# Expert rows stored by token in a mixture-of-experts kernel: indexed stores, plain loads at the end, and a shared last add

## The chip, the cores and the metric

The kernel runs on one core of one Trainium2 chip. The metric is the time of one execution on the device in microseconds (us). Three executions of the kernel before gave a median of 1539.25 us (1538.47 to 1542.8).

## What is computed

One step of a one-layer encoder for 512 prompt tokens and 32 sample tokens, 1024 wide, in float32: a mixing stage (attention and a gated recurrence), a layer of 32 experts of which each token uses four, and a last normalisation. The change concerns the experts and what follows them:

```
logits = h @ w_router + b_router
top_v, top_e = top_k(logits, 4);  gates = softmax(top_v)      # 544 tokens x 4
expert(x) = ((clip(up) + 1) * gate * sigmoid(1.702 * gate)) @ w_down[e] + b_down[e]
            where gate, up = x @ w_gate_up[e] + b_gate_up[e]  # w_gate_up 1024 x 2048, w_down 1024 x 1024
moe[token] = sum over its 4 experts of gates * expert(h[token])
x = x + gt2 * moe
y = rms_norm(x, g_final) * (1 + scale_final) + shift_final
```

So there are 544 x 4 = 2176 pairs of a token and an expert. Counted from the reference's inputs, one expert has 97 tokens and the others 91 to 41.

## The kernel before

**Names.** PE is the matrix engine, DVE the vector engine, ACT the activation engine, POOL is GpSimd, SP issues transfers. Tokens are taken in five tiles: four of 128 prompt tokens and the sample tile of 32 (`SAMPLE`, number 4). `ORDER` puts the sample tile first.

**Front.** The weights of the mixing stage stream through a ring while PE, DVE, ACT and POOL work. At step `xT` POOL also clears 57 spare groups of `ys_dram` (L1501, L1502), because the end may read them.

**Routing.** DVE ranks every pair inside its expert. Each expert has a fixed number of groups of 32 slots (`GROUPS`): 22 experts with three groups, then the largest with four, then nine with two, 88 groups or 2816 slots in all, and 57 spare groups for overflow, of which these inputs use none. The first two places are fixed to experts 0 and 1, since their weights are loaded before the routing is known. The other experts are sorted by their tokens. At step `table` PE multiplies one-hot matrices (L1902) so that each slot of each group gets four times its token's number, and DVE adds the quarter of the row that a partition handles (L1311, `tab`). An empty slot gets token 0.

**Expert loop.** For each expert SP loads `w_gate_up` in four pieces of 2 MB (`gu_even`, `gu_odd`, two buffers of 8 MB) and `w_down` in two (`down_w`, one buffer of 4 MB); a piece is issued when PE has done with the piece that it overwrites (L561, L565). POOL gathers the tokens of the next expert, 128 quarter rows of 1 KB for a group (`gather`, L1603). PE multiplies by `w_gate_up` (L1913), DVE and ACT make the activation (`gated`, L1334 to L1346, with a buffer `gu_s` and `es` for each group), PE multiplies by `w_down` (L1920), DVE adds the bias into `ysb` (`rows_out`, L1349), and POOL stores a group as one block of 32 rows at its slots in `ys_dram` (`store_rows`, L1609). All transfers share the same 16 DMA engines.

**End.** ACT issues the loads that the end needs (L868 to L872), makes the gates into diagonal matrices (L876), waits until all rows are stored, and notes `experts_done`. POOL then gathers for each tile four times 128 rows of 4 KB, one gather for each of a token's four experts, by the slot kept in `ys_row` (L1644). PE adds three of the four rows with their gates (L1978: three diagonal matrices times two halves of 512 columns, each recorded as two matmuls), DVE adds the fourth and the residual (`combine`, L1436 to L1439), ACT takes the sum of squares, DVE normalises (`last_norm`, L1446 to L1451), and SP stores the tile (L639). Each wait is written by hand. On DVE `combine` of the next tile stands ahead of `last_norm` of this one. Ahead of the end PE runs 45 filler matmuls (`fill`, L1662).

## Time and profile before

| what | value |
|---|---|
| median of three executions | 1539.25 us |
| the profiled execution | 1545.88 us |
| its span, first to last instruction | 1544.2 us |
| PE busy | 1395.2 us, 90% of the span |
| DVE, ACT, POOL busy | 680.1, 193.0, 274.1 us |
| mean granted TensorE clock, as a share of full speed | 0.957 |
| transferred | 513.81 MB, mean 333 GB/s |
| chain of waits: PE, DMA, DVE | 62%, 28%, 5% |

The profiled execution is 6.63 us above the median and the span is 1.68 us shorter than it. A share of busy time is an average over the front (to about 474 us), the expert loop (to about 1473 us) and the end, which have different limits, so what a step is worth is read from the stage in which it stands. The chain of waits is followed back from the last instruction; it names at each moment what the end was waiting for. A busy PE isn't a PE at its peak.

### The profile page before, as it was taken

The page shows a single profiled execution, that of the slowest core. Times are in us where ns is not written, and L with a number is a line of the kernel's source. Part 1 is how long each engine was busy: PE and PEld are TensorE (multiplying, and loading weights), DVE is VectorE, ACT ScalarE, POOL GpSimd, SP SyncE. Part 2 cuts the span into 40 slices and gives each one's busy share as a digit, 9 for nine tenths or more (in the row PEclk, how much of TensorE's full clock was granted, in tenths as well). Part 3 has the DMA queues.
Part 4 walks back from the last instruction along what each step waited for, and adds up shares of the span by engine and source line. Part 5 has one row for each costly group of instructions (what it writes and reads, how often), then busy time and mean ns, then how long its engine had stood idle before and what let it go on. Part 6 is the DMA issues. An engine that isn't in the chain of part 4 may idle for free.

```text
span 1544.2 us, 36106 instructions
## 1 busy us (share of the span) xinstructions
PE 1395.2 (90%) x15086; PEld 675.5 (44%) x15086; DVE 680.1 (44%) x1606; ACT 193.0 (13%) x452; POOL 274.1 (18%) x405
## 2 busy tenths in 40 slices
PE   4997999997999999999999999999999986787774
PEld 3754646774484433443344333343333432232241
DVE  1797793454363333543353333443333523222328
ACT  2313344452110000000000000000000000000011
POOL 0263022203001211112111211112111110011040
PEclk9998999999989999999999999999999998789987
DMA  9951117918386999999999999999999999999683
GB/s 337 258 169 55 55 55 274 349 43 311 122 353 241 382 417 418 421 421 419 419 418 421 420 420 418 420 421 419 419 417 420 390 420 421 422 424 421 261 285 134
DMA packets 86843, 513.81 MB, mean 333 GB/s; under 512 B 19826, under 2 KB 25240, under 8 KB 62200
## 3 DMA queue, kind: packets, MB, share of 16 engines
q1 hardware_dynamic: 58900, 455.59, 72.3%
q0 software_dynamic: 25232, 50.19, 10.0%
q10 hardware_dynamic: 2644, 7.10, 1.4%
q8 instruction: 47, 0.77, 0.2%
q14 instruction: 20, 0.16, 0.0%
HBM read 486.01 MB, written 26.70 MB: 332 GB/s over the span
## 4 chain that ended last, share of the span: by engine, by line
PE 62%; DMA 28%; DVE 5%; issue 2%; ACT 1%; POOL 1%; SPq 0%; DVEq 0%; POOLq 0%; ACTq 0%
DMA down_w<-in_w_down 25%; PE psum L1913 21%; PE psum L1920 19%; PE psum L1708 7%; PE psum L1868 3%; PE psum L1716 2%; PE psum L1687 2%; DMA front_ring<-in_w_mod 2%; PE psum L1845 1%; DMA work<-in_w_router 1%; PE psum L1815 1%; PE psum L1978 1%; DMA ys_dram<-expert_work 1%; PE psum L1656 1%; PE psum L1806 0%
## 5 line engine op out<-in xcount | busy, mean ns | idle before, releaser
L1920 PE MATMUL psum<-down_w,expert_work 128*32 128x256 f32 x5632 | 331.2, 394 | 64.7 <-DMA down_w<-in_w_down 61.1
L1913 PE MATMUL psum<-gu_even,expert_work 128*32 128x512 f32 x2880 | 312.0, 592 | 1.6 <-DVE expert_work L1329 1.6
L1913 PE MATMUL psum<-gu_odd,expert_work 128*32 128x512 f32 x2752 | 298.2, 592 | 0.0
L1920 PEld LDWEIGHTS psum<-down_w,expert_work 128*32 128x32 f32 x5632 | 185.1, 113 | 222.8 <-DMA down_w<-in_w_down 79.3
L1334 DVE TENSOR_TENSOR expert_work<-psum,expert_work 128x512 f32<-128x512 f32 x88 | 58.5, 664 | 454.1 <-PE psum L1913 454.1
L1609 POOL DMA_DIRECT2D ys_dram<-expert_work x88 | 63.9, 726 | 800.3 <-DVE expert_work L1349 763.4
L1913 PEld LDWEIGHTS psum<-gu_even,expert_work 128*32 128x32 f32 x2880 | 94.3, 110 | 209.5 <-issue 206.9
L1913 PEld LDWEIGHTS psum<-gu_odd,expert_work 128*32 128x32 f32 x2752 | 90.4, 110 | 198.1 <-issue 195.4
L854 ACT ACTIVATE expert_work<-expert_work 128x256 f32<-128x256 f32 x88 | 36.7, 417 | 962.5 <-DVE expert_work L1336 962.5
L1708 PE MATMUL psum<-front_ring,work 128*128 128x512 f32 (+2 forms) x320 | 115.3, 520 | 0.0
L1349 DVE TENSOR_TENSOR expert_work<-psum,expert_work 128x256 f32<-128x256 f32 x88 | 34.9, 411 | 153.6 <-PE psum L1920 153.6
L1603 POOL DMA_INDIRECT expert_work<-h_dram,keep x90 | 89.3, 992 | 46.5 <-POOL keep L1599 24.7
L1708 PEld LDWEIGHTS psum<-front_ring,work 128*128 128x128 f32 x320 | 60.3, 190 | 52.4 <-issue 45.1
L1346 DVE STREAM_TRANSPOSE expert_work<-expert_work 128x256 f32<-128x256 f32 x88 | 57.1, 649 | 3.0
L1868 PE MATMUL psum<-front_ring,work 128*128 128x512 f32 x128 | 57.3, 607 | 0.0
L1329 DVE STREAM_TRANSPOSE expert_work<-expert_work 128x768 f32<-128x768 f32 (+2 forms) x33 | 47.3, 1434 | 6.7 <-DMA expert_work<-h_dram,keep 6.7
L1662 PE MATMUL psum<-keep 128*128 128x128 f32 x280 | 36.9, 296 | 5.3 <-issue 4.6
L1342 DVE TENSOR_TENSOR expert_work<-expert_work 128x256 f32<-128x256 f32 x88 | 37.4, 425 | 4.7
L1344 DVE TENSOR_TENSOR expert_work<-expert_work 128x256 f32<-128x256 f32 x88 | 37.4, 425 | 3.0
L1687 PE MATMUL psum<-front_ring,raw_ring 128*32 128x128 f32 x1024 | 37.8, 306 | 0.9 <-issue 0.9
L1662 PEld LDWEIGHTS psum<-keep 128*128 128x128 f32 x280 | 35.6, 210 | 6.3 <-issue 5.3
L1868 PEld LDWEIGHTS psum<-front_ring,work 128*128 128x128 f32 x128 | 24.6, 195 | 29.8 <-issue 29.8
(365 smaller groups left out, 1144.7 us busy)
## 6 DMA issues: line engine op xcount, KB each, us to landing
gu_even<-in_w_gate_up SPq DMA_DIRECT2D x64, 2048.0 KB, 22.1
down_w<-in_w_down SPq DMA_DIRECT2D x64, 2048.0 KB, 19.3
gu_odd<-in_w_gate_up SPq DMA_DIRECT2D x64, 2048.0 KB, 22.8
front_ring<-in_w_mod SPq DMA_DIRECT2D x12, 2048.0 KB, 8.9
ys_dram<-expert_work POOLq DMA_DIRECT2D x88, 128.0 KB, 14.1
front_ring<-in_w_in SPq DMA_DIRECT2D x4, 2048.0 KB, 10.7
front_ring<-in_w_mod_final SPq DMA_DIRECT2D x4, 2048.0 KB, 11.1
ys_dram<-raw_ring POOLq DMA_DIRECT2D x1, 7296.0 KB, 42.6
```

The costliest lines, as they stand in the source:

```text
L1329: v.transpose(xgT[par][:, 0:groups].rearrange("p g k n -> p (g k) n"), xg[:, 0:groups * QW].rearrange("p (g f k) -> p g k f", g=groups, k= ...
L1334: v.tensor_tensor(gu_s[g_], psum[:, g_, :], bias_b[:, 0:2 * QW], ALU.add).then_inc(gu_added, 1)
L1342: v.tensor_tensor(gate, gate, es[g_], ALU.mult).then_inc(gu_added, 1)
L1346: v.transpose(actT[g_], up.rearrange("p (f k) -> p k f", k=KD)).then_inc(actT_ready, 1)
L1603: g.indirect_dma_start(xg[:, g_ * QW:(g_ + 1) * QW], None, h_quarters, bass.IndirectOffsetOnAxis(idx_now[:, g_:g_ + 1], 0)).then_inc(gathe ...
L1609: pool.dma_start(ys_dram[bass.ds(n * GT, GT), :].rearrange("t (u n) -> u t n", u=QUARTERS), ysb[par][g_]).then_inc(ys_stored[par], 16)
L1662: mm(dst[:, 0:P], lhsT=ident, rhs=before, start=True, stop=True)
L1687: last = mm(bank(j)[32 * q:32 * q + 32, 0:P], lhsT=c_wide[:, 32 * k:32 * k + 32], rhs=w[:, k, q * P:(q + 1) * P], start=False, stop=(k == ...
L1708: last = mm(bank(j)[0:R, 0:n], lhsT=hT[:, k, tok], rhs=w[:, k, 0:n], start=(k == 0), stop=(k == KD - 1))
L1868: last = mm(bank(j, n)[0:R, :], lhsT=catT[:, k, tok], rhs=w[:, k, :], start=(k == 0), stop=(k == KD - 1))
L1913: last = mm(psum[GT * u:GT * u + GT, g_, :], lhsT=xT[:, g_, k, :], rhs=w[:, :, u * QW:(u + 1) * QW], start=(k == 0), stop=(k == KD - 1))
L1920: last = mm(down_sum(g_)[GT * u:GT * u + GT, :], lhsT=actT[g_][:, k, :], rhs=dn_slot(c)[:, k % 4, u * QW:(u + 1) * QW], start=(k == 0), st ...
```

## The change

**Stores.** `ys_dram` is now laid out by token: row 4 x token + k is the token's k-th expert. `pair_no` replaces `tok4`, so the table holds 1 + 4 x token + k and 0 for an empty slot. DVE makes from it two tables of quarter-row numbers, `tab` for the gathers and `tab_out` for the stores; an empty slot becomes a number beyond the tensor. Gathers and stores are both indexed transfers that leave out numbers beyond a bound. `tab_out` is copied to `out_now` before an expert's stores. The clearing of `ys_dram` is gone.

**Buffers.** `tab` moves from `keep` into the experts' area, and `gu_s` and `es` have one buffer instead of four, so that DVE waits for its own last transpose before the next group (`actT_ready`). The slots that a gather leaves out keep what lay there; `xg` is cleared once.

**End.** SP loads each tile with one plain transfer of 16 KB for each token. PE adds all four rows (four diagonal matrices). DVE multiplies the sum by its row straight from PSUM and adds the residual. The last add (`row[1]`) of the four prompt tiles moves from DVE to POOL, and the sample tile goes last.

```diff
-        ys_dram = dram("ys_dram", [NG * GT, D])
+        ys_dram = dram("ys_dram", [NTOK * TOPE, D])
...
-        gu_s = [ex.take(2 * QW) for _ in range(GMAX)]
-        es = [ex.take(QW) for _ in range(GMAX)]
+        gu_s, es = ex.take(2 * QW), ex.take(QW)
...
SP
-            for n, t in enumerate(ORDER):
+            sp.wait_ge(experts_done, 1)
+            for t in range(T):
+                rows = ys_dram[TOPE * TOK[t]:TOPE * (TOK[t] + ROWS[t]), :]
+                sp.dma_start(yg[t][0:ROWS[t], :], rows.rearrange("(p k) n -> p (k n)", k=TOPE)).then_inc(fin_y[t], 16)
+            for t in range(T):
                 R = ROWS[t]
-                sp.wait_ge(f_out, n + 1)
+                if t < T - 1:
+                    sp.wait_ge(f_out, t + 1)
+                else:
+                    sp.wait_ge(f_last, 1)
...
ACT
-            for t in ORDER:
-                for k in range(1, TOPE):
+            for t in range(T):
+                for k in range(TOPE):
...
DVE
                 elif kind == "table":
+                    for x, n in ((x2_stored[0], 3), (x2_stored[1], 2), (h2_stored[0], 3), (h2_stored[1], 2)):
+                        dve.wait_ge(x, 16 * n)
+                    v.memset(xg, 0.0).then_inc(xg_clear, 1)
+                    order(v.memset(tab[:, NG:TABW], 0))
                     filled(dve, j)
-                    order(v.memset(tab[:, NG:TABW], 0))
-                    v.tensor_scalar(tab[:, 0:NG], bank(j)[:, 0:NG], quart, None, ALU.add).then_inc(done, 1)
+                    order(v.tensor_scalar(tab_out, bank(j)[:, 0:NG], float(QUARTERS), quart_less, ALU.mult, ALU.add))
+                    order(v.tensor_scalar(tab_out, tab_out, NO_ROW, None, ALU.bitwise_and))
+                    order(v.tensor_scalar(tab[:, 0:NG], tab_out, 4, 2, ALU.logical_shift_right, ALU.logical_shift_left))
+                    v.tensor_scalar(tab[:, 0:NG], tab[:, 0:NG], quart, None, ALU.add).then_inc(done, 1)
...
             def gated(n, g_):
+                if not (isinstance(n, int) and n == 0):
+                    dve.wait_ge(actT_ready, n)
...
-                dve.wait_ge(fin_y[t], 16 * TOPE)
-                order(v.scalar_tensor_tensor(out=o, in0=o, scalar=gates[0:R, TOPE * n:TOPE * n + 1], in1=group(n)[0:R, :],
-                                             op0=ALU.mult, op1=ALU.add))
-                order(v.tensor_tensor(o, o, row[0][0:R, :], ALU.mult))
+                order(v.tensor_tensor(o, group(t)[0:R, :], row[0][0:R, :], ALU.mult))
                 v.tensor_tensor(x2, x2, o, ALU.add).then_inc(f_made, 1)
...
-                v.tensor_tensor(o, o, row[1][0:R, :], ALU.add).then_inc(f_out, 1)
+                if t < T - 1:
+                    note(dve, f_normed)
+                else:
+                    v.tensor_tensor(o, o, row[1][0:R, :], ALU.add).then_inc(f_last, 1)
...
POOL
-                    order(g.memset(zeros, 0.0))
-                    pool.dma_start(ys_dram[NB * GT:NG * GT, :].rearrange("(b p) n -> p b n", p=GT),
-                                   zeros.unsqueeze(1).to_broadcast([GT, NOV, D])).then_inc(ys_cleared, 16)
...
                     g.indirect_dma_start(xg[:, g_ * QW:(g_ + 1) * QW], None, h_quarters,
-                                         bass.IndirectOffsetOnAxis(idx_now[:, g_:g_ + 1], 0)).then_inc(gathered, 16)
+                                         bass.IndirectOffsetOnAxis(idx_now[:, g_:g_ + 1], 0),
+                                         bounds_check=QUARTERS * NTOK - 1, oob_is_err=False).then_inc(gathered, 16)
...
-            def store_rows(n, g_, par):
+            def store_rows(b, n, groups, par):
                 pool.wait_ge(ys_ready, n + 2)
-                settle()
-                pool.dma_start(ys_dram[bass.ds(n * GT, GT), :].rearrange("t (u n) -> u t n", u=QUARTERS),
-                               ysb[par][g_]).then_inc(ys_stored[par], 16)
+                g.tensor_copy(out_now[par][:, 0:groups], tab_out[:, bass.ds(n, groups)]).then_inc(out_copied, 1)
+                pool.wait_ge(out_copied, b + 1)
+                for g_ in range(groups):
+                    if g_ > 0:
+                        pool.wait_ge(ys_ready, n + (g_ + 2))
+                    settle()
+                    g.indirect_dma_start(ys_quarters, bass.IndirectOffsetOnAxis(out_now[par][:, g_:g_ + 1], 0), ysb[par][g_], None,
+                                         bounds_check=QUARTERS * TOPE * NTOK - 1, oob_is_err=False).then_inc(ys_stored[par], 16)
...
-            pool.wait_ge(experts_done, 1)
-            for n, t in enumerate(ORDER):
-                R = ROWS[t]
-                for k in (1, 2, 3, 0):
-                    c = TOPE * n + k
-                    g.indirect_dma_start(yg[t][0:R, k * D:(k + 1) * D], None, ys_dram,
-                                         bass.IndirectOffsetOnAxis(ys_row[0:R, c:c + 1], 0)).then_inc(fin_y[t], 16)
+            for t in range(T - 1):
+                o = yg[t][0:ROWS[t], 0:D]
+                pool.wait_ge(f_normed, t + 1)
+                g.tensor_tensor(o, o, fP[1][0:ROWS[t], :], ALU.add).then_inc(f_out, 1)
...
PE
-            pe.wait_ge(experts_done, 1)
...
-                    for k in range(1, TOPE):
+                    for k in range(TOPE):
```

How the instructions stand on three engines, where the prediction speaks of them. Names: `final_work` is the area of the end (`yg`, `xf`, the rows and the diagonal matrices), `keep` the area of constants and small tables, `expert_work` that of the expert loop.

POOL behind the expert loop, before (the last rows; L1609 is the overflow loop's store):

```order
L1609 DMA ys_dram<-expert_work 4x32x256
L1634 REGISTER_ALU
L1634 COMPARE_AND_BRANCH
L1633 UNCONDITIONAL_BRANCH
L1644 DMA final_work<-ys_dram,keep 32x1024 x4
L1644 DMA final_work<-ys_dram,keep 128x1024 x16
```

and the same place in the changed kernel:

```order
L1620 COPY keep<-expert_work 128x1
L1626 DMA ys_dram<-expert_work,keep 8704x256
L1651 REGISTER_ALU
L1651 COMPARE_AND_BRANCH
L1650 UNCONDITIONAL_BRANCH
L1659 TENSOR_TENSOR final_work<-final_work 128x1024 x4
```

Twenty gathers have left POOL's queue, four adds of 128 x 1024 have come, and a store has become an indexed transfer with a copy of its numbers ahead of it. SP's last rows in the changed kernel, where before only the five `out` transfers stood:

```order
L574 DMA expert_work<-in_b_down 4x256
L630 REGISTER_ALU
L630 COMPARE_AND_BRANCH
L629 UNCONDITIONAL_BRANCH
L641 DMA final_work<-ys_dram 128x4096 x4
L641 DMA final_work<-ys_dram 32x4096
L649 DMA out<-final_work 128x1024 x4
L649 DMA out<-final_work 32x1024
```

The five loads stand directly behind the wait for `experts_done`, and the sample tile has moved to the end. DVE at step `table`, in the changed kernel (before there were a MEMSET of 128x4 and one TENSOR_SCALAR out of PSUM between the same neighbours):

```order
L1315 TENSOR_SCALAR keep<-keep 128x1
L1319 MEMSET expert_work 128x1024
L1320 MEMSET expert_work 128x4
L1322 TENSOR_SCALAR expert_work<-psum,keep 128x145
L1323 TENSOR_SCALAR expert_work<-expert_work 128x145
L1324 TENSOR_SCALAR expert_work<-expert_work 128x145
L1325 TENSOR_SCALAR expert_work<-expert_work,keep 128x145
L1328 CAST keep<-psum 1x57
```

The two MEMSETs stand ahead of the wait for PE, the four TENSOR_SCALARs behind it.

## Rows read from the trace of the kernel before

**Rows 1.** The page, 40 equal slices of the span: what the DMA engines moved, GB/s.

```profile
GB/s 337 258 169 55 55 55 274 349 43 311 122 353 241 382 417 418 421 421 419 419 418 421 420 420 418 420 421 419 419 417 420 390 420 421 422 424 421 261 285 134
```

**Rows 2.** Windows: busy us (instructions) of PE, PEld, DVE, ACT, POOL; PEclk, DMA share, GB/s.

```profile
785.00:1137.00 352.00, 343.69 (x4224) 135.41 (x4216) 136.14 (x297) 13.75 (x33) 58.59 (x77) 1.00 1.01 419
1262.00:1419.00 157.00, 119.51 (x1292) 43.34 (x1288) 43.79 (x96) 4.16 (x10) 18.45 (x25) 0.85 1.01 422
1497.00:1505.00 8.00, 6.10 (x8) 2.71 (x9) 3.18 (x3) 2.43 (x3) 6.25 (x6) 0.53 1.01 402
```

**Rows 3.** The chain that ended last, expert loop: start us, us, what.

```profile
536.35 20.60 PE psum L1913 x192
...
567.43 20.60 PE psum L1913 x192
...
785.24 23.33 DMA down_w<-in_w_down
...
1137.68 23.07 DMA down_w<-in_w_down
...
1169.63 27.47 PE psum L1913 x256
...
1262.39 26.41 DMA down_w<-in_w_down
...
1418.82 25.69 DMA down_w<-in_w_down
```

**Rows 4.** Waits of PE, 36 to 150 us: us in total, times, longest.

```profile
PE psum L1751 <- ACT work L724: 6.7, 4, 2.0
...
PE psum L1743 <- issue: 1.1, 1, 1.1
```

**Rows 5.** Timeline of DVE: the table, and one operation of the expert loop.

```profile
464.79 0.37 DVE L1311 TENSOR_SCALAR keep<-psum,keep 128x145 int32<-128x145 f32 x1
...
1463.28 0.29 DVE L1339 TENSOR_SCALAR expert_work<-expert_work 128x256 f32<-128x256 f32 x1
```

**Rows 6.** The chain that ended last, end of the kernel.

```profile
1474.79 8.04 DMA ys_dram<-expert_work
...
1498.90 8.18 PE psum L1978 x12
...
1529.68 1.28 DVE final_work L1436
...
1530.99 1.24 DVE final_work L1438
...
1533.47 0.07 DVE keep L1446
...
1534.77 1.30 DVE final_work L1449
...
1539.93 1.23 DVE final_work L1451
```

**Rows 7.** Timeline of PE: the filler matmuls, and two weight loads of L1978.

```profile
1480.23 9.04 PE L1662 MATMUL psum<-keep 128*128 128x128 f32 x64 [4.58 <-issue]
...
1505.62 0.19 PEld L1978 LDWEIGHTS psum<-final_work 128*128 128x128 f32 x1 [0.24 <-issue]
...
1506.05 0.19 PEld L1978 LDWEIGHTS psum<-final_work 128*128 128x128 f32 x1 [0.24 <-issue]
```

**Rows 8.** DMA issues, 441 to 465 us and from 1465: KB each, median us to landing.

```profile
gu_odd<-in_w_gate_up SPq DMA_DIRECT2D x4, 2048.0 KB, 13.8
...
out<-final_work SPq DMA_DIRECT2D x1, 128.0 KB, 2.0
```

**Rows 9.** Timeline, about 226 us: an operation of DVE and one of POOL side by side.

```profile
226.39 2.35 DVE L1107 TENSOR_TENSOR work<-work,raw_ring 128x1088 f32<-128x1088 f32 x1
...
226.26 1.33 POOL L1532 TENSOR_TENSOR raw_ring<-raw_ring,work 128x512 f32<-128x512 f32 x1
```

**Rows 10.** The page, DMA queues: packets, MB, share of 16 engines' span.

```profile
q0 software_dynamic: 25232, 50.19, 10.0%
```

More of the change, by code:

```diff
@@ L51 @@
 TABW = NG + GMAX
+NO_ROW = (1 << 20) - 1
 AHEAD = 2
@@ L240, in build @@
         idx_now = keep.take(GMAX).bitcast(I32)
+        out_now = [keep.take(GMAX).bitcast(I32) for _ in range(2)]
         by_place = keep.take(NE).bitcast(I32)
@@ L360, in build @@
         brow, bias_b = ex.take(3 * QW), ex.take(3 * QW)
+        assert ex.at <= EX_TABLES and (2 * GUC + DNC) * SLOT + EX_TABLES >= RAW + FRONT_RING * SLOT + op.at
+        tables = Carver(ex_t, EX_WORDS)
+        tables.at = EX_TABLES
+        tab, tab_out = tables.take(TABW).bitcast(I32), tables.take(NG).bitcast(I32)
         fi = Carver(fin_t, FIN_WORDS)
@@ L890, in _ @@
             note(act_e, experts_done)
-            for n, t in enumerate(ORDER):
-                R = ROWS[t]
+            for t in range(T):
+                n, R = t, ROWS[t]
                 act_e.wait_ge(f_made, n + 1)
@@ L1450, in last_norm @@
                                              op0=ALU.mult, op1=ALU.mult))
-                v.tensor_tensor(o, o, row[1][0:R, :], ALU.add).then_inc(f_out, 1)
-            combine(0, ORDER[0])
-            for n, t in enumerate(ORDER):
-                if n + 1 < T:
-                    combine(n + 1, ORDER[n + 1])
-                last_norm(n, t)
+                if t < T - 1:
+                    note(dve, f_normed)
+                else:
+                    v.tensor_tensor(o, o, row[1][0:R, :], ALU.add).then_inc(f_last, 1)
+            combine(0)
+            for t in range(T):
+                if t + 1 < T:
+                    combine(t + 1)
+                last_norm(t)
         @block.gpsimd
@@ L1481, in _ @@
                 order(g.memset(quart[GT * q:GT * q + GT, :], float(q)))
+                order(g.memset(quart_less[GT * q:GT * q + GT, :], float(q - QUARTERS)))
             note(pool, consts)
@@ L1618, in expert_pool @@
                 gather(n + groups, groups_next, b + 1)
-                for g_ in range(groups):
-                    store_rows(n + g_, g_, par)
+                store_rows(b, n, groups, par)
             with pool.Fori(0, WIDE // 2 - 1) as p_:
```

86 lines of the change are left out of this document (39 added, 47 removed).

## Prediction, made before the changed kernel was run

> **What bounds the kernel now.** I read the page first. Its slices show a plateau: from slice 14 to slice 36 the DMA engines move 417 to 424 GB/s with one dip [rows 1]. That is the expert loop. Windows inside it say which engine goes with the plateau: from 785 to 1137 us PE is busy 343.69 of 352 us while the DMA share is 1.01 and the rate 419, and from 1262 to 1419 PE is busy only 119.51 of 157 us at 422 GB/s [rows 2]. So in the second stretch the transfers bind, and in the first PE and the transfers are nearly even. The chain settles the first: early experts follow one another at PE's pace, 567.43 - 536.35 = 31.08 us; from 785.24 on the chain goes through the load of `w_down`, 23 us each time, and the period is (1137.68 - 785.24) / 11 = 32.04 us for three groups and (1418.82 - 1262.39) / 5 = 31.29 us for two [rows 3]. The transfers were behind from the start; a lead of loaded buffers hid it for ten experts. The front is bound by PE and by waits among the engines, the end by a serial chain: last store, loads, PE, then DVE tile after tile [rows 6].
>
> **The change, part by part.**
>
> *Skipped slots.* There are 88 x 32 = 2816 slots and 2176 pairs, so 640 slots go empty. Each costs 4 KB to gather and 4 KB to store: 640 x 8192 B = 5.24 MB, at 419 GB/s [rows 2] 12.5 us. That is the price if only bytes count. The periods give another: a three-group expert moves 256 more pieces of 1 KB than a two-group one (32 slots, eight pieces each) and takes 32.04 - 31.29 = 0.75 us longer [rows 3], 2.93 ns a piece, and 640 x 8 = 5120 pieces make 15.0 us. PE sets a floor: expert 22, the largest, started at 1169.63, and 20 periods of 31.08 us from 536.35 would have brought it to 1157.95, so no more than 11.7 us can be won ahead of it [rows 3]. Of the 640 empty slots, 522 lie ahead of it (22 x 96 slots, 1590 pairs) and 118 behind. By bytes that is 10.2 + 2.3 us, under the floor; by pieces 12.2 is cut to 11.7, plus 2.8, 14.5 us. The low end is 0, if a skipped slot costs what a copied one does; nothing in this trace shows a skip. I take **-12.5 us**, since the rate was measured over the whole loop and the price by pieces is a difference of two near periods. The Trainium skill, in "DMA: Bandwidth & Descriptors", Specifications, gives a core about 358 GB/s from HBM; by it the bytes would be worth 14.6 us. The plateau of 417 to 424 GB/s contradicts it, and the trace decides.
>
> *The table.* Three more operations of 128 x 145 stand between PE's table and the first gather. One of 128 x 256 takes 0.29 us, the one out of PSUM 0.37 [rows 5]; three are 0.9 to 1.1 us, less the small MEMSET of about 0.1 that moves ahead of the wait: **+0.8 us**. DMA is idle there, since both buffers are full until PE uses them, so the delay moves the whole loop. The clearing of `xg` stands ahead of the wait for PE and is hidden by it; uncovered, it would cost about one 1024-wide operation, 1.2 us [rows 6].
>
> *The clearing of `ys_dram`.* 7.3 MB less are written in the front. PE's waits there name ACT and once the issue, 1.1 us, and no DMA [rows 4]: 0, at best -1.1 us.
>
> *Single `gu_s` and `es`, longer POOL work.* DVE waits for its own last transpose, which in order it has all but finished. DVE is busy 136.14 of 352 us and POOL 58.59 [rows 2]; even twice POOL's time stays under half, and in both stretches the experts wait for PE or DMA. 0. If PE waited for DVE after all, the small lead of the early experts would pay for it first.
>
> *The end.* The last store lands at 1474.79 + 8.04 = 1482.83 [rows 6]. An indexed store takes POOL a little longer to issue; I charge 0.3 us. SP then issues the five loads. Four back-to-back loads of 2 MB have a median landing of 13.8 us [rows 8]; at 5.0 us each (2.1 MB at 419 GB/s) the first lands after 13.8 - 1.5 x 5.0 = 6.3 us, so at about 1489.4 with SP's start. PE's fillers end at 1480.23 + 9.04 = 1489.27 [rows 7]: PE has hardly a gap. A tile is now 8 matmuls, two records each, 0.43 us apart [rows 7], 6.88 us; loads come every 5.0 us, so **PE sets the pace**: 5 x 6.88 = 34.4, the last sum at S = 1523.8. DVE needs 1.28 + 1.24 + 1.30 + 1.30 = 5.1 us for a tile [rows 6] (multiply, add, the small steps from 1533.47 to 1534.77, normalise), less than PE. Behind S stand: multiply and add of the sample tile, 2.5; `last_norm` of tile 3, 2.6, to S + 5.1; then POOL's add of tile 3. POOL took 1.33 us for 512 columns [rows 9], so 2.66 for 1024. Beside POOL's operation, DVE's one of 1088 columns took 2.35 us where 1024 take about 1.24 [rows 6, 9]: it lost what POOL still had to run. So I let the sample tile's small steps wait until S + 7.8, then about 1.0 + 1.30 + 1.23, and 2.4 for a store of 128 KB (2.0 to landing [rows 8] and the issue): S + 13.7 = 1537.5, against the span's end of 1544.2, -6.7. With the 0.3 of the store: **-6.4 us**. Better end: no waiting for POOL, S + 11.3, -9.1 us. Worse: the first tile runs as before at a granted clock of 0.53 [rows 2], where 12 records took 8.18 us instead of 5.16 [rows 6, 7], 3.0 us, leaving -3.4.
>
> **Sum:** -12.5 + 0.8 + 0 + 0 - 6.4 = -18.1 us. Against the profiled execution of 1545.88 that is 1527.8; that execution lies 6.63 us above the median of 1539.25, with which the result is compared, so the forecast is **1521 us**.
>
> **Rivals.**
>
> *A skipped slot frees nothing.* A number beyond the bound may still make its transfer wait its turn. Then only the end is left: +0.8 - 6.4, 1533.6 us. For it: no row shows a skip. Against it: 1 KB pieces cost about their bytes' share (39 ns by the rate, 47 ns by the periods: 2.93 ns x 16 engines), so little of a piece is fixed. The Trainium skill, "DMA: Bandwidth & Descriptors", Rules for kernel authors, says that below 64 KB one pays mostly overhead; a group of half its rows is 64 KB, so by that rule, too, skipping would win little. The rates of rows 2, kept up beside pieces of 1 KB, speak against it here.
>
> *The clock falls ahead of the first tile.* If the loads come a few us behind the fillers, PE idles as it did ahead of 1498.90, where the clock fell to 0.53 [rows 2, 6]. A whole tile at half clock costs 6.88 us: 1528 us. For it: the same place did it before. Against it: fillers and first landing nearly meet.
>
> *Scattered writes are dear* (the slower side). The page gives POOL's queue 25232 packets and 10.0% of 16 engines' span: 0.100 x 1544.2 x 16 / 25232 = 98 ns each [rows 10]. If a scattered 1 KB write holds its engine for these 98 ns rather than 39, the 2176 x 4 = 8704 writes cost 59 x 8704 / 16 = 32 us more, and the loop is DMA-bound throughout: 1521 + 32 = 1553 us. It decides from 18.1 us x 16 / 8704 = 33 ns more a write. Against it: gathers at scattered rows run in the same queue at the plateau's rate, and the 98 ns include time that overlaps.
>
> **How the numbers follow.** The forecast has a chance of 0.75, the skip that frees nothing 0.10, the clock 0.10, dear writes 0.05. A measurement of this kernel can tell about 0.3%, 4.6 us, from no change. Forecast and clock are faster by more; the second case, 1533.6, lies 5.6 us under the median, so I count 0.06 of its 0.10 as faster and 0.04 as the same; dear writes are slower: 0.91, 0.04, 0.05. The range starts where the better ends meet, 1539.25 - 14.5 + 0.8 - 9.1 - 1.1 = 1515, and ends at 1534, which takes in the clock's case and about half of the second.
>
> **What would show it.** Right: the packets of POOL's queue and the bytes moved fall (7.3 MB for the clearing, 5.24 for the slots); the largest expert starts within a few us of 1158; `w_down` leaves the chain in the three-group stretch; the period of the two-group experts shrinks by about 0.2 us; the matmuls of the end (L1991 there) run in 6.9 us a tile from about 7 us behind the last store's landing; the last tile's chain ends about 14 us behind its sum. Wrong: a rate well under 419 GB/s in the loop (dear writes), periods of 32.0 and 31.3 us unchanged (no skip), or their records 0.86 us apart (clock). The forecast fails most easily if the transfers' gain is eaten by PE's floor or the end waits for something that I have hidden, such as the store's landing.

## The result, and the profile after

The changed kernel takes 1524.42 us (median of five runs, 1521.53 to 1529.42) against 1538.47 us for the kernel before on the same chip (five runs, 1536.31 to 1542.8). The ratio is 0.9903, with a 95% interval of 0.9886 to 0.992: 14 us faster. The forecast was 1521 us with a range of 1515 to 1534. The time and the sign are right; the way there is not, as the experiments show, and that the number came out is partly luck.

I cut each profiled execution into four pieces: the front, up to the first matmul of expert 0; the loop up to the start of the largest expert in the chain of waits (22 experts of three groups); the rest of the loop up to the end of the last `w_down` matmul; and the end. All are in us; "ratio" is the time against runs of the kernel before on the same chip.

| kernel | front | loop, ahead of the largest | loop, from the largest on | whole loop | end | median | ratio (95%) |
|---|---|---|---|---|---|---|---|
| before | 473.65 | 695.98 | 302.78 | 998.76 | 71.8 | 1538.47 | 1 |
| after | 466.09 | 685.97 | 298.16 | 984.13 | 71.9 | 1524.42 | 0.9903 (0.9886 to 0.992) |
| before, again | 466.12 | 696.12 | 302.75 | 998.87 | 73.0 | 1539.62 (one run) | |
| clear_kept | 469.21 | 685.96 | 298.18 | 984.14 | 71.7 | 1527.55 | 0.9903 (0.9877 to 0.9928) |
| gather_all | 468.68 | 685.97 | 300.38 | 986.35 | 71.8 | 1526.34 | 0.989 (0.9868 to 0.9911) |
| copy_all | 469.64 | 687.32 | 300.27 | 987.59 | 69.4 | 1531.12 | 0.9935 (0.9918 to 0.9951) |
| gather_skip | 467.69 | 692.80 | 304.60 | 997.40 | 72.4 | 1539.44 | 0.9987 (0.9965 to 1.0009) |
| block_flat | 465.67 | 686.77 | 301.00 | 987.77 | 69.4 | 1524.09 | 0.99 (0.9861 to 0.994) |
| block_outer32 | 467.48 | 686.78 | 299.02 | 985.80 | 68.6 | 1525.8 | 0.9919 (0.9896 to 0.9942) |
| block_quarters | 469.68 | 686.85 | 301.68 | 988.53 | 69.3 | 1525.19 | 0.9904 (0.9887 to 0.9921) |
| loads_late | 466.94 | 685.95 | 298.10 | 984.05 | 67.1 | 1520.12 | 0.9861 (0.9831 to 0.9892) |
| fill_more | 468.90 | 685.95 | 298.12 | 984.07 | 68.8 | 1522.76 | 0.9882 (0.9848 to 0.9915) |
| dve_adds | 473.65 | 685.93 | 299.65 | 985.58 | 68.5 | 1522.76 | 0.9881 (0.9859 to 0.9903) |
| late_three | 467.40 | 685.92 | 298.16 | 984.08 | 63.8 | 1516.61 | 0.9861 (0.9833 to 0.9888) |

Between the two profiles the loop is 14.6 us shorter and the end has the same length. The front differs by 7.6 us, but that is no gain: it scatters from 466 to 474 between executions of kernels whose fronts are alike. The pieces of the loop scatter too: dve_adds, whose loop is that of the changed kernel, took 1.5 us more behind the start of the largest expert (299.65 against 298.16), while ahead of it the kernels with the changed kernel's loop agree within 0.1 us. So a difference of 1 to 2 us behind the largest expert in one profile shows nothing.

The chain of waits in the expert loop of the changed kernel, against [rows 3] (start us, us, what):

```profile
560.32 20.60 PE psum L1927 x192
...
1058.55 20.60 PE psum L1927 x192
...
1089.64 20.60 PE psum L1927 x192
...
1152.06 27.47 PE psum L1927 x256
...
1243.35 25.20 DMA down_w<-in_w_down
...
1397.34 24.98 DMA down_w<-in_w_down
```

No transfer of `w_down` is left in the chain ahead of the largest expert. PE goes from expert to expert in (1089.64 - 560.32) / 17 = 31.14 us, its floor, where the kernel before fell to 32.04 us from 785 us on. From 1243 us on the transfers still bind, at (1397.34 - 1243.35) / 5 = 30.80 us. The windows, against [rows 2] (busy us and instructions of PE, PEld, DVE, ACT, POOL; PEclk, DMA share, GB/s):

```profile
785.00:1137.00 352.00, 351.85 (x4320) 144.15 (x4316) 138.29 (x297) 13.75 (x33) 73.01 (x90) 1.00 1.01 422
1262.00:1419.00 157.00, 115.17 (x1296) 43.60 (x1300) 44.70 (x96) 4.16 (x10) 22.44 (x30) 0.88 1.00 424
...
1470.00:1474.00 4.00, 4.00 (x5) 1.59 (x6) 2.44 (x2) 0.00 (x0) 0.00 (x0) 0.50 1.03 438
```

PE is now busy for 351.85 of 352 us. The rate is 422 GB/s in place of 419, though PE has become the limit. The page gives POOL's queue, against [rows 10] (packets, MB, share of 16 engines' span):

```profile
q0 software_dynamic: 12448, 28.19, 5.1%
```

The packets fell by half, from 25232 to 12448. Bytes went with the clearing, the slots and the gathers of the end, but copy_all below, which moves all slots, has the same 12448 packets; that was the trace's hint of something that the prediction had not priced.

The chain of the changed kernel's end, against [rows 6]:

```profile
1451.60 6.38 DMA ys_dram<-expert_work,keep
...
1458.41 11.23 DMA final_work<-ys_dram
...
1469.77 38.48 PE psum L1991 x80
1508.28 1.22 DVE final_work L1447
...
1514.07 1.75 DVE keep L919
...
1517.69 1.21 DVE final_work L1463
```

The first plain load takes 11.23 us to land, PE's 80 matmuls take 38.48 us, and behind them one small operation of DVE, 0.17 us elsewhere, takes 1.75. On PE the filler matmuls end 3.32 us ahead of the first tile, against [rows 7] (timeline of PE):

```profile
1457.41 9.04 PE L1676 MATMUL psum<-keep 128*128 128x128 f32 x64 [3.98 <-issue]
1469.77 12.49 PE L1991 MATMUL psum<-final_work 128*128 128x512 f32 x22 [3.32 <-DMA final_work<-ys_dram]
```

In the window from 1470 to 1474 above, right behind that gap, the granted clock is 0.50, the lower of the two levels: five records in 4 us.

### The profile page after: what moved, and what is told of

Read it like the earlier page. It is cut to its first block, busy times and chain, and to the rows that moved or that the text cites. A ratio compares the mean times of both kernels' runs of the same rounds, so it can differ in the third digit from the quotient of the medians.

```text
span 1522.1 us, 36307 instructions
## 1 busy us (share of the span) xinstructions
PE 1392.1 (91%) x15106; PEld 681.3 (45%) x15106; DVE 678.8 (45%) x1601; ACT 194.4 (13%) x457; POOL 297.2 (20%) x426
## 3 DMA queue, kind: packets, MB, share of 16 engines
q0 software_dynamic: 12448, 28.19, 5.1%
## 4 chain that ended last, share of the span: by engine, by line
PE 77%; DMA 15%; DVE 5%; issue 1%; ACT 1%; POOL 0%; SPq 0%; DVEq 0%; POOLq 0%; ACTq 0%
PE psum L1927 33%; PE psum L1934 20%; DMA down_w<-in_w_down 11%; PE psum L1722 8%; PE psum L1882 3%; PE psum L1991 3%; PE psum L1730 2%; PE psum L1701 2%; DMA front_ring<-in_w_mod 2%; PE psum L1859 1%; DMA final_work<-ys_dram 1%; DMA work<-in_w_router 1%; PE psum L1829 1%; PE psum L1670 1%; PE psum L1849 1%
## 5 line engine op out<-in xcount | busy, mean ns | idle before, releaser
L1934 PE MATMUL psum<-down_w,expert_work 128*32 128x256 f32 x5632 | 323.5, 389 | 57.1 <-DMA down_w<-in_w_down 53.0
L1620 POOL COPY keep<-expert_work 128x3 int32 (+4 forms) x32 | 5.9, 186 | 687.6 <-DVE expert_work L1365 687.6
L1614 POOL DMA_INDIRECT expert_work<-h_dram,keep x90 | 92.9, 1032 | 48.2 <-POOL keep L1610 27.4
L1626 POOL DMA_INDIRECT ys_dram<-expert_work,keep x88 | 88.7, 1008 | 61.4 <-POOL keep L1620 24.7
L1991 PE MATMUL psum<-final_work 128*128 128x512 f32 (+1 forms) x80 | 38.5, 644 | 3.3 <-DMA final_work<-ys_dram 3.3
```

Of the source, the lines that this page charges most:

```text
L1614: g.indirect_dma_start(xg[:, g_ * QW:(g_ + 1) * QW], None, h_quarters, bass.IndirectOffsetOnAxis(idx_now[:, g_:g_ + 1], 0), bounds_check=Q ...
L1626: g.indirect_dma_start(ys_quarters, bass.IndirectOffsetOnAxis(out_now[par][:, g_:g_ + 1], 0), ysb[par][g_], None, bounds_check=QUARTERS * ...
L1934: last = mm(down_sum(g_)[GT * u:GT * u + GT, :], lhsT=actT[g_][:, k, :], rhs=dn_slot(c)[:, k % 4, u * QW:(u + 1) * QW], start=(k == 0), st ...
L1991: last = mm(bank(t, b)[0:R, :], lhsT=gate_diag[0:R, t, k, 0:R], rhs=yg[t][0:R, at_:at_ + CW], start=(k == 0), stop=(k == TOPE - 1))
```

## The experiments

**My theory at first** was the prediction's: skipped slots shorten the loop. The rivals were that the front's 7.6 us are a gain of their own, and that something else about the stores is what saves.

**before_again** is the kernel before, once more:

> The kernel before, unchanged, profiled once more. In the two profiles at hand the expert loop (first matmul with w_gate_up to the last with w_down) took 998.8 us before and 984.2 in the changed kernel, the end behind it 71.75 and 71.84, and the loop began at 473.65 and 466.09 us. Theory: the earlier start is scatter of the front between executions, so this profile may start its loop anywhere from 465 to 475, with a loop of 998.8 and an end of 71.8, each within 1.5 us. Rival: the change shortened the front by 7.6 us, and the loop starts at 473.6 within 1 us again.

Its front took 466.12 us and its loop 998.87. The front's difference is scatter between executions; the gain lies in the loop.

**copy_all** undoes the skip on both sides:

```diff
-        ys_dram = dram("ys_dram", [NTOK * TOPE, D])
+        ys_dram = dram("ys_dram", [NTOK * TOPE + NG * GT, D])
...
-                    v.tensor_scalar(tab[:, 0:NG], tab[:, 0:NG], quart, None, ALU.add).then_inc(done, 1)
+                    order(v.tensor_tensor(tab_out, tab_out, spare, ALU.min))
+                    v.tensor_scalar(tab[:, 0:NG], tab[:, 0:NG], float(4 * NTOK - 4), quart, ALU.min, ALU.add).then_inc(done, 1)
```

> The changed kernel, but an empty slot is copied: its gather reads a row of the last token and its store writes to a spare row of its own. Theory (the gain is the pieces not carried): the loop goes back to 998.8 us, 1 us more or less, and the kernel to about 1538 us. Price by bytes alone: 984.2 + 12.5 = 996.7. Rival (the gain comes from the indexed stores or the new layout, not from the skip): the loop stays at 984.2. If scattered writes are dearer than block writes, the loop comes out above 1000.

The loop came to 987.59 us. With every slot copied, 11.2 of the 14.6 us stayed: my theory fell here. Only 3.5 us hang on the skip as long as the rest of the change is in place, 1.35 ahead of the largest expert and 2.1 behind its start, where the pieces scatter by 1.5. The median is 1531.12 us; by the ratios, 0.9935 against 0.9903, the skip is worth some 5 us, with intervals that just touch. Something in how a group is stored had been left out of the sum.

**gather_all** undoes it on the gathers alone:

```diff
-                    v.tensor_scalar(tab[:, 0:NG], tab[:, 0:NG], quart, None, ALU.add).then_inc(done, 1)
+                    v.tensor_scalar(tab[:, 0:NG], tab[:, 0:NG], float(4 * NTOK - 4), quart, ALU.min, ALU.add).then_inc(done, 1)
```

> The changed kernel, but the gathers copy empty slots too (a row of the last token); the stores still leave them out. Half of the pieces saved are carried again, 640 x 4 = 2560. Theory (a piece costs 2.93 ns whichever way it goes): 7.5 us more, a loop of 991 to 992 us, kernel about 1531. Rival 1 (writes cost more than reads): a loop under 989. Rival 2 (reads cost more): above 995.

The loop takes 986.35 us, 2.2 more, all of it behind the start of the largest expert; ahead of it PE hides the gathers' bytes. Of the 2.2 us little is shown, since dve_adds took 1.5 more there with no edit in its loop, and the ratio, 0.989, is no worse than the changed kernel's.

**clear_kept** puts back a clearing of 7.3 MB in the front:

```diff
+        spare_dram = dram("spare_dram", [NOV * GT, D])
...
+                    pool.dma_start(spare_dram.rearrange("(b p) n -> p b n", p=GT),
+                                   zeros.unsqueeze(1).to_broadcast([GT, NOV, D])).then_inc(ys_cleared, 16)
```

> The changed kernel, but POOL still clears 7.3 MB of a spare DRAM tensor at the place where ys_dram was cleared. Theory (the clearing was hidden): the loop starts between 464 and 474 us as by chance, its length is 984.2, and the median is that of the changed kernel, 1524 us within 3. Rival (the clearing cost the front its 7.6 us): the loop starts at 473 or later and the median is about 1532.

Its ratio is the changed kernel's, 0.9903, and the loop and the end are alike. The clearing was hidden, as far as a ratio with an interval of 0.5% can tell.

**The second theory** was that the block store itself is dear. The clue is the packets, halved where indexed stores took the place of block stores. **block_flat** leaves the kernel before as it is but for one word:

```diff
-                pool.dma_start(ys_dram[bass.ds(n * GT, GT), :].rearrange("t (u n) -> u t n", u=QUARTERS),
+                pool.dma_start(ys_dram[bass.ds(n * GT, GT), :].rearrange("t (u n) -> (t u) n", u=QUARTERS),
```

> The kernel before, with one edit: the block store of a group's output is written to its 128 KB as 128 rows of 1 KB in the order of the SBUF partitions (one run of memory), not as 4 x 32 strips at a stride of 4 KB. As many stores, as many bytes; the four quarters of a slot land in different rows of ys_dram, so the rows that the end gathers are mixed and the output is another one. Theory A (what the change saved in the expert loop is mostly the block store itself, its shape and its small packets, since the change without any skipped slot kept 11.2 of the 14.7 us): the loop, from the first matmul of expert 0 to the last of w_down, shrinks from 998.8 us to 986 to 990, and the packets of POOL's queue fall from 25232 to some 12000 to 17000. Theory B (it is not the block store's shape; the indexed transfers' order or the skip is what saves): the loop stays within 1.5 us of 998.8 and the time within 3 us of before. If packets fall and the time doesn't, the small packets are no cost. The end is as before, 71.8 us.

The page of block_flat, POOL's queue:

```profile
q0 software_dynamic: 16784, 50.05, 9.5%
```

The loop took 987.77 us, the median is 1524.09, and the ratio is 0.99: this line alone, with every slot copied and the end's code as before, gives as much as the whole change, though its rows are mixed. The packets fell by 25232 - 16784 = 8448, which is 96 for each of the 88 stores, with the same bytes.

**block_outer32** tells apart why. Its pieces are again 1 KB and never touch, but the outer step counts 32 and not 4:

```diff
-                pool.dma_start(ys_dram[bass.ds(n * GT, GT), :].rearrange("t (u n) -> u t n", u=QUARTERS),
-                               ysb[par][g_]).then_inc(ys_stored[par], 16)
+                pool.dma_start(ys_dram[bass.ds(n * GT, GT), :].rearrange("t (u n) -> (t u) n", u=QUARTERS)
+                               .rearrange("(b a) n -> a b n", a=GT), ysb[par][g_]).then_inc(ys_stored[par], 16)
```

> The kernel before, with the block store written as 128 pieces of 1 KB again, none beside the next, but with 32 outer steps of 4 pieces in place of 4 outer steps of 32. The bytes and the 128 KB they land in are the same; the quarters of a slot land in different rows, so the end gathers mixed rows and the output is another one. Theory A (the outer step of 4 is what makes 144 packets of a store and costs the loop 11 us): some 48 packets a store, 16784 in POOL's queue, and a loop of 987 to 989 us as with the flat store. Theory B (pieces that don't touch in memory are what costs): packets and loop as before, 25232 and 998.8 us. A mixed outcome, fewer packets with the loop at 998 us, would say that small packets are no cost and the flat store won by writing memory in order.

The page, POOL's queue, and the windows of [rows 2] for this kernel:

```profile
q0 software_dynamic: 16784, 50.05, 9.7%
```

```profile
785.00:1137.00 352.00, 351.27 (x4308) 142.48 (x4304) 135.56 (x297) 13.74 (x33) 55.05 (x79) 1.00 1.01 425
1262.00:1419.00 157.00, 113.15 (x1280) 42.81 (x1280) 45.71 (x100) 4.16 (x10) 16.98 (x25) 0.88 1.01 426
```

As many packets as the flat store and a loop of 985.80 us. So scattered pieces cost nothing; the outer step of 4 did. The same bytes now move at 425 and 426 GB/s, where the kernel before moved 419 and 422.

**block_quarters** keeps every address and cuts the store in four:

```diff
-                pool.dma_start(ys_dram[bass.ds(n * GT, GT), :].rearrange("t (u n) -> u t n", u=QUARTERS),
-                               ysb[par][g_]).then_inc(ys_stored[par], 16)
+                for u in range(QUARTERS):
+                    pool.dma_start(ys_dram[bass.ds(n * GT, GT), u * QW:(u + 1) * QW],
+                                   ysb[par][g_][GT * u:GT * u + GT, :]).then_inc(ys_stored[par], 16)
```

> The kernel before, with each block store cut into four, one for each quarter of the columns: 32 partitions of 1 KB each to 32 rows at a stride of 4 KB, so that the same pieces go to the same addresses and the output stays the same; POOL issues four stores for one, about 1 us each by its issues in the trace, 9 us more an expert of three groups, which its idle time covers. Theory A (the store's outer step of 4 costs): four stores with an outer step of 32 make at most 48 packets each, and whether the loop shrinks depends on the small ones: with 16 small packets and 32 rows a store, 64 small ones a group in place of 112, the loop is 992 to 996 us. Theory B (the stride costs): 998.8 us or more, up to 1005 if the issues delay the gathers behind them.

Its page, POOL's queue, and its window:

```profile
q0 software_dynamic: 23824, 50.07, 9.9%
```

```profile
785.00:1137.00 352.00, 351.23 (x4306) 141.73 (x4302) 135.56 (x297) 13.74 (x33) 105.96 (x184) 1.00 1.01 425
```

The loop took 988.53 us, better than either theory expected, with 23824 packets, nearly as many as before. So it is not the number of packets as such. POOL is busy for 106 of 352 us with four times the stores, and that costs nothing. This kernel computes what the kernel before computes, with one store rewritten (and the counts of the waits for it), and its median of 1525.19 us (ratio 0.9904) is the changed kernel's gain.

What the three have in common is that the outer step is no longer 4. The Trainium skill, "DMA: Bandwidth & Descriptors", section "Why a DMA increments its semaphore by 16 and not by 1", says that a transfer is spread over the largest number of engines up to 16 that divides the slowest dimension of both its sides. By that rule the old store ran on 4 engines and all other forms on 16. The packets agree: the trace's records show for one old store 32 packets of 4 KB, 96 of 16 bytes and 16 of 4 bytes, as if 4 engines had 8 packets of data each and 12 engines 8 empty ones. Their times say the same: of the 32 data packets of the last store in the kernel before, which run from 1479.88 to 1482.30 us, never more than 4 are under way at once, while up to 13 are in the last store of block_outer32 and 14 in that of block_flat, and these are through in 1.66 and 1.43 us. The empty packets take 10.8 ns each on average. From 480 to 1450 us the records hold 8126 of them, 8126 x 10.8 / 16 = 5.5 us of each engine's time, and the 16 KB packets of the weights, some 23000, took 625.4 ns on average against 619.2 in block_outer32, 23000 x 6.2 / 16 = 8.9 us. Together that is 14.4 us, and the loops differ by 13.0. The records don't name their engine, so which engines held the data is not seen, and the runs don't separate the empty packets from the crowding on four engines.

**gather_skip** asks for the skip's own price, on the kernel before:

```diff
                     g.indirect_dma_start(xg[:, g_ * QW:(g_ + 1) * QW], None, h_quarters,
-                                         bass.IndirectOffsetOnAxis(idx_now[:, g_:g_ + 1], 0)).then_inc(gathered, 16)
+                                         bass.IndirectOffsetOnAxis(idx_now[:, g_:g_ + 1], 0),
+                                         bounds_check=QUARTERS * NTOK - 1, oob_is_err=False).then_inc(gathered, 16)
```

> The kernel before, with the skip on the gathers alone: an empty slot has an index out of bounds and its 4 KB aren't read; the block stores stay. 640 slots, 2.62 MB less. The prediction's price for bytes (419 GB/s) gives -6.2 us, its price by pieces (2.93 ns x 2560) -7.5 us, and the table adds 0.3 to 0.8: a loop of 992 to 993 us against 998.8, if a skipped slot saves its share also while the transfers bind throughout. Rival: the skip saves little (the change with all gathers copied lost only 2.2 us): a loop of 995.5 to 998.5. In both the end stays at 71.8 us.

The chain of waits in its loop:

```profile
810.43 23.02 DMA down_w<-in_w_down
...
1128.74 22.86 DMA down_w<-in_w_down
...
1160.49 27.47 PE psum L1920 x256
```

The kernel before has its loads of the same two experts at 1137.68 us [rows 3] and here:

```profile
817.66 23.44 DMA down_w<-in_w_down
```

The period over these ten three-group experts is (1128.74 - 810.43) / 10 = 31.83 us against (1137.68 - 817.66) / 10 = 32.00: 0.17 us less. By bytes, the 522 empty slots ahead of the largest give 522 x 4096 B / 419 GB/s / 22 = 0.23 us for an expert, 5.1 us in all; the largest expert starts 3.2 us earlier. So the skip saves 60 to 75% of its bytes' price there. Behind it nothing is won (304.60 us against 302.78), and the whole loop gains 1.4 us: the time, 0.9987 with an interval across 1, is not told from no change. Why the skip gave nothing there stays open; the periods of single experts there scatter by more than the 1.2 us that the 118 slots would be worth.

The same period without the old store: block_flat is bound by transfers from 1025 us on.

```profile
1025.98 22.43 DMA down_w<-in_w_down
...
1120.66 22.90 DMA down_w<-in_w_down
...
1152.44 27.47 PE psum L1913 x256
```

(1120.66 - 1025.98) / 3 = 31.56 us over three experts, 0.48 less than 32.04. PE's pace is 31.1. So the store's form covers half of the distance to PE's floor in each expert, the lead of the early experts covers most of the rest, and the skip on top gives no more than 1.35 us ahead of the largest (687.32 to 685.97). That is why the skip is worth so little there in the changed kernel: a floor that the prediction had reckoned with was almost reached without it.

**The end.** The theory was that ACT's loads, issued just ahead, delay the first tile, and that the cold first tile follows from it. **loads_late** moves four of them to SP's queue, behind the tile that each belongs to:

```diff
                 sp.dma_start(yg[t][0:ROWS[t], :], rows.rearrange("(p k) n -> p (k n)", k=TOPE)).then_inc(fin_y[t], 16)
+                if t > 0:
+                    sp.dma_start(xf[t][0:ROWS[t], :], x2_dram[TOK[t]:TOK[t] + ROWS[t], :]).then_inc(fin_x[t], 16)
...
-            for t in range(T):
-                act_e.dma_start(xf[t][0:ROWS[t], :], x2_dram[TOK[t]:TOK[t] + ROWS[t], :]).then_inc(fin_rows, 16)
+            act_e.dma_start(xf[0][0:ROWS[0], :], x2_dram[TOK[0]:TOK[0] + ROWS[0], :]).then_inc(fin_rows, 16)
```

> The changed kernel, with one edit in the end: the loads of the hidden state's four full tiles (2.1 MB in 4) are moved from ACT's queue, where they are issued ahead of the last store's landing, to SP's queue, each behind the load of its tile's expert rows. Theory A (the first tile's expert rows land 11.2 us after their issue because ACT's loads are still on the way; PE then idles 3.3 us and its first tile runs at a granted clock of 0.5): the first load lands 6 to 8 us after its issue, PE has next to no gap and a first tile of 6.9 us, and the end shrinks from 71.8 to 65 to 68 us; the time falls by 4 to 6.5 us. Theory B (the landing is the price of the four gathers that stand behind one another in the queue, whatever ACT does): it lands 10 to 12 us after its issue and the end stays within 1 us of 71.8. The loop stays at 984.

The timeline of PE in its end:

```profile
1458.80 9.04 PE L1680 MATMUL psum<-keep 128*128 128x128 f32 x64 [4.56 <-issue]
1467.67 36.53 PE L1995 MATMUL psum<-final_work 128*128 128x512 f32 x80
```

SP issued the first load at 1459.32. It landed 8.0 us later, at the upper end of what I expected, where it had taken 11.2, and PE began on its tile at 1467.67 with no gap behind the fillers. The end fell from 71.9 to 67.1 us and the time to 1520.12, so the size of the gain is right. In the chain of waits the matmuls still took 36.4 us and not 34.4, because of the clock at the very end (windows of PE alone: busy us, clock, DMA share, GB/s):

```profile
1496.00:1500.00 4.00, 4.00 (x11) 1.00 0.32 131
1500.00:1504.00 4.00, 4.00 (x6) 0.53 0.07 29
```

**fill_more** bridges the gap with work instead:

```diff
-            fill(psum[:, 0, :], 45)
+            fill(psum[:, 0, :], 60)
```

> The changed kernel with 60 idle matmuls ahead of the last tiles instead of 45. 45 took 9.04 us, so 15 more take about 3.0 us and end within 0.5 us of the first tile's landing, 3.3 us after the end of the 45. Theory A (the 3.3 us of idle PE drop the granted clock to 0.5, and that costs 3.1 us in the first tile): first tile 6.9 us instead of 10.0, the end shrinks from 71.8 to 68.5 to 69 us, the time by about 3 us. Theory B (the clock there falls for another reason, or the 15 matmuls themselves run late): the first tile stays at 9 to 10 us and the end within 0.7 us of 71.8, or longer if they overshoot.

The chain of its end:

```profile
1460.06 12.39 PE psum L1676 x94
1472.45 35.47 PE psum L1991 x80
```

The gap is closed, the matmuls take 35.47 us in place of 38.48, and the end 68.8 us in place of 71.9, as theory A had it. So 3 us of the end were the price of the low clock behind 3.3 idle microseconds. Not every such gap is followed by it. In dve_adds, whose code is the same up to there, and in copy_all the gap was only a little shorter (timeline of PE; dve_adds first):

```profile
1478.71 21.70 PE L1984 MATMUL psum<-final_work 128*128 128x512 f32 x50 [3.10 <-DMA final_work<-ys_dram]
...
1476.36 23.84 PE L1995 MATMUL psum<-final_work 128*128 128x512 f32 x55 [2.64 <-DMA final_work<-ys_dram]
```

There the granted clock stayed at 1.00 in the first tile, and the 80 matmuls took 36.5 and 36.4 us behind the same 45 fillers. So whether the changed kernel pays the 3 us can differ between executions.

**dve_adds** gives the last add of the four prompt tiles back to DVE:

```diff
-                if t < T - 1:
-                    note(dve, f_normed)
-                else:
-                    v.tensor_tensor(o, o, row[1][0:R, :], ALU.add).then_inc(f_last, 1)
+                v.tensor_tensor(o, o, row[1][0:R, :], ALU.add).then_inc(f_out if t < T - 1 else f_last, 1)
```

> The changed kernel with one part undone: the last add of the four full tiles goes back from GpSimd to VectorE. DVE's tile takes 1.2 us more, 6.3 of PE's 6.9 us, so the tiles' pace stays PE's; in the last tile's chain GpSimd's add no longer holds VectorE's small operation for 1.75 us, but VectorE adds 1.2 us itself. Theory A (the part is worth next to nothing with PE as the pace): the end within 0.7 us of 71.8, the time the same. Theory B (VectorE becomes the pace of the tiles once more): the end 3 us longer or more. The loop stays at 984.

Its chain:

```profile
1478.71 36.50 PE psum L1984 x80
1515.23 1.22 DVE final_work L1447
...
1520.31 1.23 DVE final_work L1460
...
1522.04 0.16 DVE keep L919
...
1524.07 1.21 DVE final_work L1460
```

The small operation that POOL's add had held for 1.75 us takes 0.16, and the work behind the last matmul takes 1527.7 - 1515.23 = 12.5 us in place of 13.8. The other 2.0 us by which this end is shorter are PE's clock, which did not fall in its first tile. Theory A's range, 0.7 us, is missed on the short side, and not by the clock alone: without it the difference is 1.4 us. Sharing the adds with GpSimd was no gain in this profile; it cost those 1.4 us. The ratios, 0.9881 and 0.9903, have overlapping intervals, so the time doesn't settle it.

**late_three** adds to loads_late that PE sums three rows and DVE the fourth:

```diff
-                    for k in range(TOPE):
+                    for k in range(1, TOPE):
...
-                order(v.tensor_tensor(o, group(t)[0:R, :], row[0][0:R, :], ALU.mult))
+                order(v.scalar_tensor_tensor(out=o, in0=o, scalar=gates[0:R, c:c + 1], in1=group(t)[0:R, :],
+                                             op0=ALU.mult, op1=ALU.add))
+                order(v.tensor_tensor(o, o, row[0][0:R, :], ALU.mult))
```

> The changed kernel with the hidden state's loads behind the tiles' loads on SP, as in loads_late, and one more edit in the end: PE adds three of a token's four rows and VectorE the fourth, from SBUF, with its multiplication by the gate. PE's tile then takes 6 matmuls, 5.2 us, in place of 8 and 6.9; DVE's takes 1.3 us more, about 6.2; a tile's loads (2.1 and 0.5 MB at 425 GB/s) take 6.2 us. Theory A (in loads_late PE's pace sets the end): the pace becomes 6.2 us, 5 tiles 2 to 4 us shorter, the end 63 to 66 us against 67.1. Theory B (the loads set the pace, PE's and DVE's busy times hide in it): the end stays at 66.5 to 68 us, since only the last tile's 1.7 us of PE are saved and DVE's 1.3 us are added.

The chain of its end:

```profile
1484.54 1.29 DVE final_work L1451
1485.86 2.05 DVE final_work L1453
...
1491.96 1.29 DVE final_work L1451
1493.28 2.04 DVE final_work L1453
...
1499.37 1.28 DVE final_work L1451
```

The end is 63.8 us, inside theory A's range, but not by its reason: from the third tile on DVE sets the pace, at 1491.96 - 1484.54 = 7.42 us a tile in place of 6.2, for the larger part because a multiplication of 1.24 us takes 2.04 beside POOL's add. What is gained lies elsewhere: DVE no longer waits for PE's last tile, which ran at the lower clock in loads_late. It begins on that tile 1499.37 - 1451.48 = 47.9 us behind the last `w_down` matmul, against 1504.24 - 1450.99 = 53.2 in loads_late, and 2.1 us of this go back in a longer chain behind it. The median is 1516.61 us. Its ratio is that of loads_late, 0.9861, so only the profile puts it ahead. Both beat the changed kernel's 0.9903 in their medians.

## Why the prediction came out, and which steps failed

The range held, the sign was right, and the median lies 3.4 us above the forecast. But two terms were wrong and offset one another: the loop was to give 12.5 us and gave 14.6 (the table's 0.8 falls into the front), the end was to give 6.4 and gave nothing. That the sum still came near is luck: a gain that it did not have stood in for two that did not come.

- **"What bounds the kernel now"** held in every part: PE and transfers nearly even in the three-group stretch, transfers alone in the two-group stretch, and the floor of PE. The largest expert was to start no more than 11.7 us earlier; it started 10.0 earlier against the loop's begin. The period of the two-group experts was to shrink by about 0.2 us and shrank by 0.49, from 31.29 to 30.80; in block_outer32, which skips nothing, it is 30.9, so most of that, too, is the store's form.
- **"Skipped slots", -12.5 us,** is the step that failed. Its price for one slot was somewhat high where it could be seen (0.17 us an expert measured on the gathers, 0.23 by bytes), and its place in the sum was wrong: with the floor almost reached by other means the skip is worth 3.5 us in the loop of the changed kernel, and on the gathers alone 1.4 us in the kernel before. The term by pieces, 2.93 ns from 32.04 - 31.29 us, took for a price of pieces a difference in which the store's form may have had its part.
- **What took its place** is a term that the sum didn't have: removing the block store. I counted the new stores' cost at 0.3 us and never asked what the old ones cost beyond their bytes. The page gave 25232 packets for 50.19 MB, and I used that number only for a rival. The old store's outer step of 4 costs 10 to 13 us of the loop, by the three runs that change only its form. Their ends, too, are 2.4 to 3.2 us shorter (68.6 to 69.4 us against 71.8), but PE's clock there scatters by 2 us between executions, so that part isn't shown.
- **"The table", +0.8 us.** DVE's four operations took from 456.08 to 457.33, 0.9 us more than the one of [rows 5]; this agrees with the term, and the scatter of the front hides it in the time.
- **The clearing, 0 us,** was right as far as clear_kept can tell. It writes 57 blocks of 128 KB, 7.5 MB; the 7.3 MB of the prediction are 7296 KB.
- **Single `gu_s` and `es`, longer POOL work, 0 us,** fits: PE is busy for 351.85 of 352 us and POOL for 73.
- **"The end", -6.4 us.** Three pieces. From the last `w_down` matmul to PE's start 17.3 us were forecast (10.4 for the store's landing, 0.3 for its issue, 0.3 for SP's start and 6.3 for the load) and 19.55 measured: the store landed earlier, in 6.38 us, but the load took 11.23 us and not 6.3, as it was worked out from four loads with nothing else under way [rows 8], while here ACT's 4.7 MB stood ahead. PE's five tiles were to take 34.4 and took 38.48; 3 us of the excess are the clock behind the gap and 1 us the clock in the last tile, 0.77 from 1504 to 1508 us. Behind S, the last sum, stood 13.8 us where 13.7 were forecast. 2.3 + 4.1 + 0.1 is the 6.5 us that the end missed.
- **The rivals.** "A skipped slot frees nothing" is wrong as a mechanism, by the 0.17 us an expert in gather_skip; copy_all, which is that case made real, kept 11 us of the loop all the same. "The clock falls ahead of the first tile" came true with less than half of its price: half a tile ran cold and not a whole one, 3 us and not 6.88. "Scattered writes are dear" fell: the loop ran at 422 GB/s with the changed kernel's indexed stores, and at 425 in block_outer32, whose 1 KB pieces never touch.

## What to carry to other kernels

Price what a change removes as carefully as what it adds: a transfer's form can add a cost beside its bytes. Packets per transfer far above bytes / packet size were the hint here, but only a hint: block_quarters has nearly as many packets as the kernel before and is as fast as the others. Where the slowest step of a store's pattern counts few, as the 4 did here, rewrite or cut the store so that it counts more (32 and 128 here) and measure; one rewritten store gave the gain of a redesign. Gains that end at the same floor don't add, so ask of each what the other leaves, and work out a first load's landing with all that stands ahead of it on other queues.

## What the runs showed of the hardware that was not expected

- A store of 128 KB in 128 pieces of 1 KB makes 144 packets with an outer step of 4 and 48 with one of 32, with the same bytes, and the whole plateau moves from 419 to 425 GB/s. Cut in four it makes 128 packets, and the plateau is at 425 GB/s as with 48.
- A row that an indexed transfer skips still has a place in its packet: the records of the changed kernel hold packets of 3076, 2056, 1036 and 16 bytes, which is 4 KB with one to four rows replaced by 4 bytes. One with all four skipped takes 10.8 ns on average where a full one takes 161.
- The clock fell to 0.53 in loads_late from 1500 to 1504 us though PE had been busy without a gap since 1458.80, on the last tile of 32 rows. So the clock falls not only behind a gap, and, as dve_adds and copy_all show, not behind every gap of some 3 us.
- POOL's add of 1024 columns, 2.35 us, held a DVE operation of 0.17 us for 1.75 us and stretched a multiplication from 1.24 to 2.04 us.
